# Router stage by token tiles, with unread bf16 products in TensorE's pauses

**Profile.** The page is one execution under the profiler, slowest core; times in us unless marked ns, Lnnn a source line. Parts: engine busy times, 40 slices in busy tenths (PEclk is TensorE's granted clock), DMA queues, the critical chain, the costliest instruction groups (busy, mean ns, idle before and its releaser), DMA issues.

```text
span 1894.4 us, 30210 instructions
## 1 busy us (share of the span) xinstructions
PE 1814.0 (96%) x10998; PEld 1575.6 (83%) x10998; DVE 1248.4 (66%) x1690; ACT 1078.9 (57%) x1546; POOL 87.9 (5%) x81
## 2 busy tenths in 40 slices
PE   6999999799999989999989999999999999999998
PEld 3897788688878869799979889988789997978997
DVE  5677666789989956565556665556565556656555
ACT  6555665478778747554453454455554445755443
POOL 2000000100000000100010000010110001000000
PEclk8899999899999989999999999999999999999999
DMA  8655754389989943465555565554355555435552
GB/s 332 141 162 199 250 173 134 111 304 375 365 324 376 356 143 112 134 199 189 188 177 157 167 200 189 188 177 146 126 172 188 181 190 178 132 112 190 188 188 78
DMA packets 104328, 373.67 MB, mean 197 GB/s; under 512 B 12968, under 2 KB 13552, under 8 KB 104226
## 3 DMA queue, kind: packets, MB, share of 16 engines
q1 hardware_dynamic: 101010, 362.29, 56.2%
q0 software_dynamic: 3216, 9.97, 2.2%
HBM read 369.06 MB, written 3.15 MB: 196 GB/s over the span
## 4 chain that ended last, share of the span: by engine, by line
PE 87%; DVE 5%; ACT 5%; issue 2%; DMA 1%; POOL 0%; SPq 0%; DVEq 0%; ACTq 0%; POOLq 0%
PE work L1397 54%; PE acc L1397 31%; ACT s_whi L756 2%; DVE s_wlo L763 2%; PE work L1406 2%; ACT s_xth L955 1%; DMA s_raw<-in_weights 1%; ACT s_xf L1168 1%; DVE s_xtl L2248 0%; DVE s_h L2237 0%; ACT s_arena L931 0%; POOL s_rs L813 0%; DVE s_arena L2480 0%; DVE s_xs L2229 0%; ACT s_xf L1015 0%
## 5 line engine op out<-in xcount | busy, mean ns | idle before, releaser
L763 DVE TENSOR_TENSOR s_wlo<-s_raw,s_whi 128x1024 fp32r<-128x1024 f32 x666 | 802.1, 1227 | 425.7 <-ACT s_whi L756 424.7
L756 ACT CAST s_whi<-s_raw 128x1024 fp32r<-128x1024 f32 x684 | 702.3, 1049 | 474.6 <-PE work L1397 303.5
L1397 PE MATMUL work<-s_xth,s_whi 128*128 128x256 f32 x1696 | 486.9, 287 | 7.1 <-DVE s_wlo L763 5.5
L1397 PE MATMUL work<-s_xtl,s_whi 128*128 128x256 f32 x1696 | 482.6, 285 | 0.0
L1397 PE MATMUL work<-s_xth,s_wlo 128*128 128x256 f32 x1696 | 482.6, 285 | 0.0
L1397 PEld LDWEIGHTS work<-s_xth,s_whi 128*128 128x128 f32 x1696 | 328.1, 193 | 14.2 <-issue 12.2
L1397 PEld LDWEIGHTS work<-s_xtl,s_whi 128*128 128x128 f32 x1696 | 328.3, 194 | 1.3 <-issue 0.2
L1397 PEld LDWEIGHTS work<-s_xth,s_wlo 128*128 128x128 f32 x1696 | 328.1, 193 | 0.0
L1397 PE MATMUL acc<-s_whi,s_oth 128*128 128x512 f32 x768 | 301.4, 392 | 3.1 <-DVE s_otl L2194 3.1
L1397 PE MATMUL acc<-s_wlo,s_oth 128*128 128x512 f32 x768 | 300.0, 391 | 0.0
L1397 PE MATMUL acc<-s_whi,s_otl 128*128 128x512 f32 x768 | 299.6, 390 | 0.0
(11 more groups left out here) (319 smaller groups left out, 1680.0 us busy)
## 6 DMA issues: line engine op xcount, KB each, us to landing
s_raw<-in_weights SPq DMA_DIRECT2D x684, 512.0 KB, 4.3
s_gb<-in_brow POOLq DMA_DIRECT2D x12, 512.0 KB, 5.2
bias_rows<-s_arena POOLq DMA_DIRECT2D x1, 2048.0 KB, 46.8
s_h<-in_x SPq DMA_DIRECT2D x1, 1024.0 KB, 11.1
s_arena<-bias_rows POOLq DMA_DIRECT2D x2, 512.0 KB, 7.7
out<-s_h SPq DMA_DIRECT2D x2, 512.0 KB, 2.8
s_cst<-in_cst SPq DMA_DIRECT2D x1, 900.0 KB
s_arena<-bias_rows POOLq DMA_DIRECT2D x2, 256.0 KB, 5.6
```

The source lines that it names most:

```text
L756: act.copy(whi[:, k % SPL, :], raw[:, k % RAW, :]).then_inc(hi_made, 1)
L763: eng.tensor_tensor(wlo[:, k % SPL, :], raw[:, k % RAW, :], whi[:, k % SPL, :].bitcast(F32), ALU.subtract)\
L1397: return pe.matmul(o, lhs, rhs, start=start, stop=stop, **kw)
```

**Timings so far.**

| | before |
|---|---|
| time, median of 3 runs | 1891.1 us |
| the profiled execution's own time | 1896.13 us |
| its span | 1894.4 us |
| TensorE (PE) busy | 1814.0 us, 96% |
| VectorE (DVE) busy | 1248.4 us, 66% |
| ScalarE (ACT) busy | 1078.9 us, 57% |
| mean granted TensorE clock | 0.978 |
| chain that ended last | PE 87%, DVE 5%, ACT 5%, issue 2%, DMA 1% |

**Computes.**

```python
x = x + g1 * token_mixer(...)                    # ends with m @ w_out
h = rms_norm(x, norm2_w[l]) * (1.0 + sc2) + sh2
x = x + g2 * hier_moe(h, ...)

def hier_moe(h, w_rg, b_rg, w_re, b_re, w_e_gate, w_e_up, w_e_down):
    pg = jax.nn.softmax(t @ w_rg + b_rg, axis=-1)           # 4 groups
    p_top, g_top = lax.top_k(pg, 1)
    oh_g = jax.nn.one_hot(g_top[:, 0], N_GROUPS)
    le = (t @ w_re + b_re).reshape(T, N_GROUPS, EXPERTS_PER_GROUP)
    le_g = jnp.einsum('tge,tg->te', le, oh_g)
    v2, e2 = lax.top_k(le_g, TOPK_IN_GROUP)
    ...
    for gi in range(N_GROUPS):
        a = silu(einsum('td,edf->tef', t, w_e_gate[gi])) * einsum('td,edf->tef', t, w_e_up[gi])
        y = y + einsum('tef,te,efd->td', a, comb[:, gi], w_e_down[gi])
```

**Modification.** The last token tile of the output product is made by column halves, one for all four weight tiles and then the other, and a new semaphore tells that the first half is there. The residual update and the square of that tile go by the same halves. The norm's transposes fill one bank with four 128 x 128 blocks of one token tile (before: two blocks of either tile), and the modulation on ScalarE and VectorE goes by token tiles. The router takes the tokens as the stationary operand and the 36 weight columns as the moving one, so its logits come out with a token on each partition; the copy and the transposition of before go away, and the step needs two banks. The 0/1 masks for the rank of each token are bf16 and use the tiles `IDB` and `DROP`, which are set anew for their later use in `res2`. TensorE runs 40, 24 and 48 bf16 products of 128 columns whose results nobody reads, in front of the second tile's transposes, the rank product and the gather. VectorE makes the low parts of the first expert's weights at other places of its order: two behind the first tile's low parts, the third behind the selection matrices.

```diff
-    add("router", None, 3)
+    add("router", None, 2)
...
+                elif s.name == "norm":
+                    j = a
+                    for t in range(NT if j == 1 else 0):
+                        full_wait(act, u + 2 * t)
+                        for c in range(4):
+                            ins = act.activation(XF[:, c, t * P:t * P + P], v4(u + 2 * t)[:, c, :], ACT.Identity,
+                                                 bias=MODC[:, 2, c:c + 1], scale=MODC[:, 3, c:c + 1])
+                        ins.then_inc(done[(u + 2 * t) % WB], 1)
+                        x_parts_hi(t)
...
-                    for t in range(NT):
-                        h_wait()
-                        mean_sq_h(t, 0)
-                        split.upto(s.k + 2 + t)
+                    h_wait()
+                    mean_sq_h(0, 0)
+                    for c in range(2):
+                        nh += 1
+                        if c:
+                            split.upto(s.k + 2)
+                        act.wait_ge(h_ready, nh)
+                        ins = act.activation(area(13348 + 512 * c, 512), H[:, 1, 512 * c:512 * c + 512], ACT.Square, scale=float(D) ** -0.5,
+                                             accum_out=SS[:, 1 + c:2 + c])
+                    tell_dve(ins)
                     act.preload_act_table_set("natural_log_exp_and_others")
-                    x_parts_hi(0)
...
+                for c in range(2 if by_half else 0):
+                    for j in range(n - tail, n):
+                        ins = mm3(ACC[:, 2 * NT - 2 + c, :], xs_(x, kcs[j], S - P, S),
+                                  w(k + j, 512 * c, 512 * c + 512), False, j == n - 1)
+                        if c == 1:
+                            ins.then_inc(used if j < n - 1 else acc_full, 1)
+                    if c == 0:
+                        ins.then_inc(half_full, 1)
+
+            def spin(n, o):
+                for _ in range(n):
+                    mm(o[:, 0:P], IDB[:], DROP[:])
...
+                    for q in range(4 if a < 2 else 0):
+                        t, half = divmod(q, 2)
+                        begin(u + q)
+                        if q == 2:
+                            pe.wait_ge(masks_set, 1)
+                            spin(40, bank(u + q))
+                        if half == 0:
+                            pe.wait_ge(xs_ready, NT + t + 1)
+                        for c in range(4):
+                            ins = tr(bank(u + q)[:, c * P:c * P + P],
+                                     XS[:, t, (4 * half + c) * P:(4 * half + c + 1) * P])
+                        fin(ins, u + q)
...
                 elif s.name == "router":
                     begin(u)
-                    for kc in range(KC):
-                        if kc % 2 == 0:
-                            done_wait(pe, norm_u[kc // 2])
-                        ins = mm(bank(u)[0:36, 0:S], SMW[:, kc, 8:44], XF[:, kc, :], kc == 0, kc == 7)
+                    for t in range(NT):
+                        for kc in range(KC):
+                            if kc % 4 == 0:
+                                done_wait(pe, norm_u[2 * t + kc // 4])
+                            ins = mm(bank(u)[:, 64 * t:64 * t + 36], XF[:, kc, t * P:t * P + P],
+                                     SMW[:, kc, 8:44], kc == 0, kc == 7)
                     fin(ins, u)
 
-                    done_wait(pe, u)
+                    b = bank(u + 1)
                     begin(u + 1)
-                    for t in range(NT):
-                        ins = mm(bank(u + 1)[:, 64 * t:64 * t + 36], RLT[:, t * P:t * P + P], IDENT[0:36, 0:36])
-                    fin(ins, u + 1)
-
+                    spin(24, b)
                     hear_dve()
...
+                    strict, one = IDB[:], DROP[:]
+                    mm(b[:, 0:4], strict, OHB[:, 0, :])
...
+                    if a == 0:
+                        begin(u)
+                        spin(48, bank(u))
                     pe.wait_ge(xs_lo, NT)
                     pe.wait_ge(selr_ready, a + 1)
...
-                    link(dve.tensor_copy(IDB[:], IDENT))
-                    link(dve.tensor_scalar(DROP[:], cst("strict"), 1.0, DROPPED, ALU.subtract, ALU.mult))
+                    dve.tensor_copy(IDB[:], cst("strict"))
+                    dve.tensor_copy(DROP[:], cst("one")).then_inc(masks_set, 1)
...
                 elif s.name == "res1":
...
                     row = gb_row()
                     by_row(0, row)
                     update(0)
-                    split.upto(s.k + 1)
-                    by_row(1, row)
-                    update(1)
+                    dve.wait_ge(half_full, 1)
+                    half(0)
                     scale(0, ask(0, 0))
-                    split.upto(s.k + 2)
-                    scale(1, ask(1, 0))
-                    split.upto(s.k + 3)
+                    dve.wait_ge(acc_full, 2 * nacc + 2)
+                    half(1)
+                    hear_act()
+                    nvar += 1
+                    dve.scalar_tensor_tensor(VAR[:, (nvar - 1) % 2, 0:1], SS[:, 1:2], EPS, SS[:, 2:3],
+                                             ALU.add, ALU.add).then_inc(var_ready, 1)
+                    scale(1, nvar)
+                    modulated_half(norms[1].u, 0)
...
+                    link(dve.tensor_copy(IDB[:], IDENT))
+                    link(dve.tensor_scalar(DROP[:], cst("strict"), 1.0, DROPPED, ALU.subtract, ALU.mult))
                     first = ask(0, 4)
...
                 elif s.name == "router":
-                    for q in (1, 3):
-                        modulated(norms[1].u, q)
+                    modulated_half(norms[1].u, 1)
                     x_parts_lo(0)
-                    full_wait(dve, u)
-                    free(dve.tensor_copy(RLT, bank(u)[0:36, 0:S]), u)
-                    u += 1
+                    split.upto(s.k + 2)
                     full_wait(dve, u)
...
                     tell_pe(ins)
+                    split.upto(s.k + 3)
```

More of the change, by code:

```diff
@@ L498, in build @@
         IDB, DROP = sb("idb", [P, P], BF16), sb("drop", [P, P], BF16)
+        OHB = sb("ohb", [P, NT, NG], BF16)
         BA = sb("ba", [P, 2, 8])
@@ L646, in build @@
         rel_set = sem("rel_set")
+        half_full = sem("half_full")
+        masks_set = sem("masks_set")
         conv_done = sem("conv_done")
@@ L1025, in _ @@
                     act.copy(MROW, ACC[0:2, mod_bank(a), :]).then_inc(mod_rows, 1)
-                elif s.name in ("norm", "gather"):
-                    j = 1 if s.name == "gather" else a
-                    for q in (0, 2) if j < 2 else ():
+                elif s.name == "gather":
+                    for q in (0, 2):
                         full_wait(act, u + q)
@@ L1033, in _ @@
                             ins = act.activation(XF[:, ch, :], v2(u + q)[:, c, :], ACT.Identity,
-                                                 bias=MODC[:, 2 * j, ch:ch + 1],
-                                                 scale=MODC[:, 2 * j + 1, ch:ch + 1])
+                                                 bias=MODC[:, 2, ch:ch + 1], scale=MODC[:, 3, ch:ch + 1])
                         ins.then_inc(done[(u + q) % WB], 1)
[L1037 to L1042, removed]
+                        for x in (q, q + 1):
+                            done_wait(act, u + x)
+                            x_split(x, XTh)
+                elif s.name == "norm":
[7 more added lines that the diff above has]
+                        x_parts_hi(t)
+                    if j == 1:
                         split.upto(s.k + 4)
@@ L1497, in sel_r, with rows_acc @@
                 return selt_r(g)[:, t * P:t * P + P] if g == 2 else selt_r(g)[:, t, :]
-            def rows_acc(x, kcs, k, first, last, it=None, per=None, x_waits=False, norm=None, mixed=None, heads=None):
+            def rows_acc(x, kcs, k, first, last, it=None, per=None, x_waits=False, norm=None, mixed=None, heads=None, by_half=False):
                 nonlocal nacc
@@ L1529, in rows_acc @@
                     ins.then_inc(used, 1)
-                for t in range(NT if tail else 0):
+                for t in range(NT - by_half if tail else 0):
                     for j in range(n - tail, n):
@@ L1823, in _ @@
                              norm=1 + 2 * a if a else None, mixed=(u - 4, u - 2) if a == 3 else None,
-                             heads=mixed if a in (1, 4) else None)
+                             heads=mixed if a in (1, 4) else None, by_half=a == 0)
                 elif s.name == "router":
                     begin(u)
-                    for kc in range(KC):
-                        if kc % 2 == 0:
-                            done_wait(pe, norm_u[kc // 2])
-                        ins = mm(bank(u)[0:36, 0:S], SMW[:, kc, 8:44], XF[:, kc, :], kc == 0, kc == 7)
+                    for t in range(NT):
[4 more added lines that the diff above has]
+                                     SMW[:, kc, 8:44], kc == 0, kc == 7)
```

(33 more changed lines are left out.)

**Estimate beforehand.** The prediction took a chain of waiting steps from the output product to the first gather as the bound, with TensorE-bound experts behind it. Terms: 5.4 + 0.5 - 0.3 = 5.6 us, giving 1885.5 us, range 1883.0 to 1888.3.

**After the run.** About level: a run takes 0.29% less time than it did.

| | time, median | range, runs | ratio to the kernel before (95% interval) |
|---|---|---|---|
| before | 1891.41 us | 1888.65 to 1896.51, 12 | |
| after | 1885.78 us | 1884.54 to 1892.45, 12 | 0.9971 (0.9959 to 0.9983) |

The kernel is 0.29% faster, about 5.5 us by the ratio. The runs of either kernel fall into two groups: before, seven near 1891 us and three near 1896, with two between; after, eight near 1885.5 and four near 1892. The traces show why positions have to be counted from a common point: the output product ends anywhere from 341.3 to 347.9 us in the traces of this study, and what differs lies ahead of the steps that the change is about.

The account below looks back on a forecast made before the run.

Parts of the forecast that it names:

- the gain up to the bias addition: From the output product to the logits' bias addition: forecast to start about 5.4 us earlier, with VectorE free at 357.0.
- the gain from there to the second gather: Behind the bias addition: the 5.8 us to the first gather stay; 0.5 us booked for a 1.3 us faster gather.
- What bounds the stretch: From 342 us to the first gather every step waits for the one before; what this gives back moves the end.
- The scaled rows 3.5 us earlier: Second token tile's norm: by halves, scaled rows at 351.3 us instead of 354.8, 3.5 us earlier.
- ScalarE as the limit: Ahead of the router: table load, two tiles of modulation and one of high parts put ScalarE's last operand near 354.9.
- VectorE free for the logits at 357.0: Before the bias addition: VectorE, with two low parts of 1.2 us each put ahead, is free at 357.0.
- The second router half in 1.85 us: Router, second tile: 16 passes at 0.115 us take 1.85 us, without copy and transposition; the router took 4.54 before.
- The unread products keep the clock up and are worth 0.5 us: Before the gather: unread products should keep up the 0.71 clock; a 1.3 us faster gather is mostly lost, 0.5 booked.
- its router term: Router by tiles: only the second tile's 16 passes remain, at 0.115 us each, 1.85 us.
- The masks made again cost 0.3 us: At the end of the experts: making the two masks again costs 0.3 us.
- The forecast's way to slower: Clock falls before the 112 unread products: 13 us instead of 7, router passes and transposes double, end near 1895.5; slower 0.05.

**Why the prediction was right, and where its terms were wrong.**

The main cause of the measured gain is that TensorE starts the steady expert stage 5.5 us sooner after the output product. 3.06 of these come from the unread products, which shorten the time that TensorE's clock is at half from 20.5 to 6.8 us: with them taken out alone, the second gather began at 162.09 us behind the output product instead of 159.03 (164.53 before). 1.56 come from the halves of the last tile (1.77 when the unread products are there), and 0.88 from the router and modulation by tiles with VectorE's new order. These are positions in one trace of each kernel. At the end of the traces the unread products are still worth 2.88 us, the halves 0.44 with the unread products and 1.66 without, and tiles and order nothing (0.71 behind before), so the smaller shares are less sure. The fastest runs point the same way: 1884.54 us for the full change, 1887.29 without the unread products, 1889.07 without the halves, 1888.65 before. The ratios to before, 0.9971 with the unread products and 0.9977 without, are too close for their intervals to tell apart.

The forecast of 1885.5 us met the measured 1885.78, and its range held it. That the number met so closely is in part luck: the gain up to the bias addition was 1.49 us less than forecast (3.91 for 5.4) and the gain from there to the second gather 1.09 more (1.59 for 0.5).

- **What bounds the stretch.** It was forecast that from the output product to the gather each step waits for the one before, and that what this chain gives back moves the end. Right as far as the second gather: 5.41 us gained at the second expert were 5.50 us there, 128 us later. At the end of the profiled pair 3.83 were left.
- **The scaled rows 3.5 us earlier.** Measured 3.38. But the forecast gave it all to the halves. With the halves undone alone, the scaled rows came 5.45 us behind the output product (3.95 with the halves, 7.33 before), so 1.88 of it stayed: VectorE no longer makes weights' low parts (1.2 us each) between the steps of the two tiles, and scales the first tile ahead of the second tile's rows. The halves made 1.50.
- **ScalarE as the limit, its last operand for the router near 354.9 us in the trace, VectorE free for the logits at 357.0.** Right: 354.8 and 357.1.
- **The second router half in 1.85 us, so the bias addition 5.4 us earlier.** This step failed. The half took 3.51 us and the bias addition came 3.91 us earlier. The same 16 passes had just taken 1.95 us for the first tile; the granted clock was 0.92 from 350 to 356 us and 0.51 from 356 to 362. With 1.95 us again, VectorE, free at 357.1, could have made the addition 1.24 us sooner, 5.15 us ahead of before.
- **The unread products keep the clock up and are worth 0.5 us.** This failed in both halves. They did not hold the clock through the router, where it fell 7.7 us behind the output product, and they were worth 3.06 us, not 0.5. Of these, 1.67 are already there at the bias addition (11.08 us behind the output product against 12.75 without them), where the forecast booked nothing for them, as it took full clock for granted in its router term. Another 1.04 came between the bias addition and the products for the shares (16.98 us against 18.02 without them), and the last 0.35 behind the second expert's start, which no step explains. Against the kernel before, the part from the bias addition on gained 1.59 us: 0.63 up to the shares (17.61 before), 0.87 from the shares to the second expert (3.51 us against 4.38, where the clock had been at half again), and 0.09 behind that. The forecast overlooked the 0.87. It is not the unread products' own: without them this piece took 3.51 us too, as the clock was back before it began.
- **The masks made again cost 0.3 us.** Two operations of 0.21 us lie between the second tile's rows and its update. That update began 1.58 us after the rows' first operation; in the kernel before with unread products alone, which makes no masks there, 1.45. So 0.13 us there; what that is at the end was not measured.

The Trainium skill, "TensorE: Matmul & The Clock Gate", section "What's actually happening", says that the low level is the default and activity releases it. The traces agree on two levels, and on the unread products bringing the clock back sooner: 6.8 us at half with all three groups, 20.5 with none. The same page of the Trainium skill, in its section "HAM oscillation — how this bites in real kernels", lays the fall to pauses between products. The trace after does not fit that alone: the clock fell with TensorE's records busy for 5.20 of 6 us and no pause over 0.40 us since the output product, so a small pause in the records was no safeguard. What TensorE did before that fall was 2.40 us of bf16 products, then fp32 transposes and 16 fp32 passes of 36 columns. Whether the transposes or the short passes were the reason was not tried.

The forecast's way to slower, 112 unread products at 0.12 us each and 13 us in sum, did not come: they took 2.40, 2.75 and 3.28 us, 8.4 in sum. The 24 ran at half clock, at 0.11 each, and so did the first of the 48, until the clock was back. The 24 held the rank product up by 0.9 us, but VectorE took its result only 1.3 us after it was done, and the 48 ended as the gather's matrix was ready.

That the profiled pair ends only 3.83 us apart, after 5.50 at the second gather, stays open. The second half of the experts gives back 0.37 us, the stages behind it the rest (0.60 by the first layer's residual, 0.70 behind that). The loss follows no single part of the change: without the unread products it is 1.49 us (2.44 at the second gather, 0.95 at the end), without the halves 0.34 (3.73 and 3.39), and with unread products alone in the kernel before there is none (2.30 and 2.46).

**What to carry to other kernels.**

Time a latency chain at the clock that its own neighbours will leave TensorE in, not at the one of the row that was copied: here one 16-pass block took 1.95 us and then 3.51 us within the same step. Cheap products whose results nobody reads can be worth more than a shortened chain (3.06 of 5.50 us here), because they also speed up what follows the pause. They must end inside their pause, though: with the first 40 left out, the 48 began at the low clock and held the gather up by 0.5 us. Turning a product of 16 passes of 256 columns into 32 passes of 36 columns did not shorten it here when all 32 ran at half clock on the chain (6.88 us against 5.71 with the old copy and transposition); it paid where the clock was up or the first half was hidden behind the second tile's work.

**What was not expected of the hardware.**

- The clock fell to 1.2 GHz within a stretch in which TensorE's records showed 5.20 of 6 us busy, 7.7 us behind the end of the dense products. With the first 40 unread products alone it fell at the same distance (5.21 of 6 us busy), and without the halves too, there after a pause of 1.96 us.
- 144 unread products in the kernel before, 72 of them in one pause, left 3.4 us at half clock in the whole stretch, less than the 6.8 us of the kernel after with 112; the old router, with 256 moving columns a pass, stood behind them. The gather still began no earlier (21.15 us against 20.80).
- The small fp32 passes depend on the clock almost in full: 32 of them took 6.88 us at half clock, 0.215 each, and 16 took 1.95, 0.12 each, at full.
